# Spectra of the long-convolution filters from even and odd lags, and a rescheduled first stage

## The edit

Positions are sorted by parity (`parity`): the first 128 rows of a filter are its even lags, the others its odd lags. The cosine and sine tables cover 128 frequencies, and the other 128 are kept in mirrored order, where the even and the odd part are subtracted instead of added (`join_lags`, on VectorE). So the matmuls of the spectra are half as many, ScalarE copies the odd parts alone, and VectorE makes two sums and two differences for each filter. The sums of absolute values are made as 128 columns instead of 512. The low parts of row tiles 0 to 11 move from VectorE to GpSimd. A sixth ring buffer comes in at piece 21, the stages of the filters lie on other ticks, pair products begin at tick 21 instead of 24 and cover more of the ticks, the second raw weight tile is asked for after piece 14 instead of 16, and the last filter weights (`w3`) are read in two transfers after the small rows have landed instead of in four at once.

```diff
@@ -157,13 +164,16 @@
     t = np.arange(L)[:, None].astype(np.float64)
     theta = np.pi * (2 * np.arange(L)[None, :] + 1) / (2 * L)
     tau = np.arange(P)[:, None].astype(np.float64) - (L - 1) / 2
+    parity = np.concatenate([np.arange(0, L, 2), np.arange(1, L, 2)])
+    mirrored = np.concatenate([theta[:, :P], theta[:, :P - 1:-1]], axis=1)
 
     def pairs(cos, sin):
         return np.stack([cos.reshape(-1, 2, P), sin.reshape(-1, 2, P)], axis=2).reshape(-1, 4, P)
 
-    lag = pairs(np.cos(t * theta), np.sin(t * theta)).reshape(2, P, 4 * P).transpose(1, 0, 2)
-    centred = pairs(np.cos(tau * theta), np.sin(tau * theta))
-    c["lag"] = np.ascontiguousarray(lag.reshape(P, 2 * 4 * P)).astype(f32)
+    angle = (t * theta[:, :P])[parity]
+    lag = np.concatenate([np.cos(angle), np.sin(angle)], axis=1).reshape(2, P, 2 * P).transpose(1, 0, 2)
+    centred = pairs(np.cos(tau * mirrored), np.sin(tau * mirrored))
+    c["lag"] = np.ascontiguousarray(lag.reshape(P, 2 * 2 * P)).astype(f32)
     c["fwd"] = np.ascontiguousarray(centred.reshape(P, 4 * P)).astype(f32)
     c["inv"] = np.ascontiguousarray(centred.transpose(2, 1, 0).reshape(P, 4 * P) / L).astype(f32)
 
...
@@ -480,22 +516,23 @@
         bias.unsqueeze(1).to_broadcast([P, vecs, 8]), ALU.add).then_inc(s.ada_stored, 1)
 
 
-FILTER_TICK = (1, 6, 11, 16)
-STAGE_TICK = (0, 2, 3, 4)
+FILTER_TICKS = ((1, 2, 3, 4), (5, 7, 8, 9), (10, 12, 13, 14), (15, 16, 17, 18))
+LOWS_AFTER = {1: 0, 3: 1}
 SQUARE_TICK = 7
-SPLIT_HIGH = {20: 0, 26: 1}
-SPLIT_LOW = {21: 0, 26: 1}
+SPLIT_HIGH = {19: 0, 23: 1}
+SPLIT_LOW = {20: 0, 24: 1}
 SHIFT_TICK = {14: 0, 19: 1, 25: 2}
-PAIR_TICK = {24 + n: [(i, 2 * (n % 4)), (i, 2 * (n % 4) + 1)] for n in range(7) for i in (n // 4,)}
-PAIR_REST = [(1, 6), (1, 7)] + [(i, k) for k in range(8, 12) for i in range(2)]
+PAIR_TICK = {21 + n: [(n // 4, 2 * (n % 4)), (n // 4, 2 * (n % 4) + 1)] for n in range(8)}
+PAIR_TICK.update({29: [(0, 8), (0, 9)], 30: [(0, 10), (0, 11)]})
+PAIR_REST = [(1, k) for k in range(8, 12)]
 SCALE_TICK = {11: (0, 1), 12: (2, 3), 13: (4, 5), 15: (6, 7), 17: (8, 9), 18: (10, 11), 20: (12, 13), 21: (14, 15)}
 
 
 def filter_stage(tick):
 
-    for f, first in enumerate(FILTER_TICK):
-        if tick - first in STAGE_TICK:
-            return f, STAGE_TICK.index(tick - first)
+    for f, ticks in enumerate(FILTER_TICKS):
+        if tick in ticks:
+            return f, ticks.index(tick)
     return None
 
 
...
@@ -522,16 +559,19 @@
         sp.dma_start(b.rows[:], g.rows).then_inc(s.rows_in, 16)
         sp.dma_start(b.mlpw[:], g.mlpw).then_inc(s.rows_in, 16)
         for p in range(ADA_PIECES):
-            if p >= ADA_RING:
-                sp.wait_ge(s.ada_pe_used, p - ADA_RING + 1)
-            sp.dma_start(b.ada_ring[p % ADA_RING], g.ada_first[p].rearrange("p (h k n) -> p h k n", h=2, k=2)).then_inc(
-                s.ring_landed[p % ADA_RING], 16)
+            if p == LATE_PIECE:
+                sp.wait_ge(s.flt_sd, 11)
+                sp.wait_ge(s.flt_abs, 16)
+            elif p >= ADA_RING:
+                sp.wait_ge(s.ada_pe_used, ring_before(p) + 1)
+            sp.dma_start(b.ada_ring[ring_slot(p)], g.ada_first[p].rearrange("p (h k n) -> p h k n", h=2, k=2)).then_inc(
+                ring_in(s, ring_slot(p))[0], 16)
             if p == 2:
                 sp.dma_start(b.lag[:], g.lag.rearrange("p (a c) -> p a c", a=2)).then_inc(s.core_in, 16)
                 sp.dma_start(b.sink[:], g.ev_sink.to_broadcast((P, HEADS))).then_inc(s.core_in, 16)
-            if p == 12:
+            if p == RAW_TICK[0]:
                 load_raw(sp, b, s, 0, l0_weights(g, 0), (KT, P))
-            if p == 16:
+            if p == RAW_TICK[1]:
                 load_raw(sp, b, s, 1, l0_weights(g, 1), (KT, P))
         sp.wait_ge(s.core_in, 32)
         for i in (2, 3):
...
@@ -539,27 +579,31 @@
 
     @blk.gpsimd
     def _(pool):
+        pool.wait_ge(s.rows_in, 48)
         for o in range(2):
-            for side in range(2):
-                pool.dma_start(b.w3[o][64 * side:64 * side + 64, :],
-                               g.hy_w3[0, :, 2048 * o + BW * side:2048 * o + BW * side + BW]).then_inc(s.flt_in, 16)
+            pool.dma_start(b.w3[o][:], g.w3[o]).then_inc(s.flt_in, 16)
         pool.dma_start(b.decay[:], g.decay.rearrange("p (a c) -> p a c", a=2)).then_inc(s.flt_in, 16)
 
-        def bias_row(f):
-            if f > 0:
-                pool.wait_ge(s.flt_sd, 3 * f)
-            pool.dma_start(b.hybias[:], g.hy_bias[:, f // 2, 512 * (f % 2):512 * (f % 2) + 512]).then_inc(s.flt_in, 16)
-
-        bias_row(0)
+        bias = g.hy_bias.rearrange("a o (c j n) -> j a (o c) n", c=2, j=4)
+        for j in range(4):
+            pool.dma_start(b.hybias[32 * j:32 * j + 1], bias[j]).then_inc(s.flt_in, 16)
         for q in range(4):
             pool.wait_ge(s.ada_pe_used, 2 + q)
             pool.dma_start(b.hT[:, 4 * q:4 * q + 4, :], g.hT[:, 4 * q:4 * q + 4, :]).then_inc(s.x_in, 16)
+        def low_parts(j):
+
+            for k in range(4 * j, 4 * j + 4):
+                pool.wait_ge(s.norm_high, k + 1)
+                nc.gpsimd.tensor_tensor(b.xl[:, :, k, :], b.nu[:, k % 2, :].rearrange("p (v t) -> p v t", v=2),
+                                        b.xh[:, :, k, :].bitcast(F32), ALU.subtract).then_inc(s.norm_low, 1)
+
         for f in range(4):
             o, c = f // 2, f % 2
-            if f < 3:
-                bias_row(f + 1)
             pool.wait_ge(s.k_scaled, 4 * (f + 1))
             pool.dma_start(g.kf_d[o, c], b.kstage[:, f % 2]).then_inc(s.k_out, 16)
+            if f in LOWS_AFTER:
+                low_parts(LOWS_AFTER[f])
+        low_parts(2)
         pool.wait_ge(s.k_out, 64)
 
     @blk.tensor
...
@@ -615,29 +660,24 @@
             if stage == 1:
                 pe.wait_ge(s.flt_abs, 4 * f + 4)
                 for i in range(4):
-                    last = nc.tensor.matmul(ps[4][32 * i:32 * i + 32, :], b.ones[:, 0:32], b.flt_abs[:, i, :], start=True,
-                                            stop=True, skip_group_check=True)
+                    for j in range(4):
+                        last = nc.tensor.matmul(ps[4][32 * j:32 * j + 32, 0:P], b.ones[:, 0:32],
+                                                b.flt_abs[:, i, P * j:P * j + P], start=(i == 0), stop=(i == 3),
+                                                skip_group_check=True)
                 last.then_inc(s.flt_sum, 1)
             if stage == 2:
                 pe.wait_ge(s.row_kept, rows_kept("filter", f))
-                nc.tensor.matmul(ps[5][0:1, :], b.quads[:, 0:1], b.sabs[:], start=True, stop=True)
-                for i in range(4):
-                    last = nc.tensor.transpose(ps[4][:, P * i:P * i + P], b.sabs[:, P * i:P * i + P], b.ident)
-                last.then_inc(s.flt_sum, 1)
+                nc.tensor.transpose(ps[4][:, 0:P], b.sabs[:], b.ident).then_inc(s.flt_sum, 1)
                 pe.wait_ge(s.core_in, 32)
                 pe.wait_ge(s.flt_sd, 3 * f + 2)
-                for m in (1, 3):
-                    for h in range(2):
-                        last = nc.tensor.matmul(ps[2 + m // 2], b.lag[:, h, m * P:(m + 1) * P], b.flt_d[:, h, :],
-                                                start=(h == 0), stop=(h == 1))
-                    last.then_inc(s.k_mm, 1)
+                for odd in range(2):
+                    nc.tensor.matmul(ps[2 + odd], b.lag[:, odd, P:2 * P], b.flt_d[:, odd, :], start=True,
+                                     stop=True).then_inc(s.k_mm, 1)
             if stage == 3:
                 pe.wait_ge(s.flt_sd, 3 * f + 3)
-                for m in (0, 2):
-                    for h in range(2):
-                        last = nc.tensor.matmul(ps[4 + m // 2], b.lag[:, h, m * P:(m + 1) * P], b.flt_s[:, h, :],
-                                                start=(h == 0), stop=(h == 1))
-                    last.then_inc(s.k_mm, 1)
+                for odd in range(2):
+                    nc.tensor.matmul(ps[4 + odd], b.lag[:, odd, 0:P], b.flt_s[:, odd, :], start=True,
+                                     stop=True).then_inc(s.k_mm, 1)
 
         pe.wait_ge(s.cond_ready, 2)
         for tick in range(ADA_PIECES):
...
@@ -691,14 +731,12 @@
         for side in range(2):
             a.activation(b.mlp2[64 * side:64 * side + 64, :], b.mlp0[:], ACT.Sin).then_inc(s.curved, 1)
 
-        def keep_spectra(f, parts):
-
-            for m in parts:
-                act.wait_ge(s.k_mm, 4 * f + (m // 2 + 1 if m % 2 else 2 + m // 2 + 1))
-                if f >= 2:
-                    act.wait_ge(s.k_out, 16 * f)
-                a.activation(b.kstage[:, f % 2, m, :], ps[2 + m // 2 if m % 2 else 4 + m // 2], ACT.Copy).then_inc(
-                    s.k_scaled, 1)
+        def keep_odd(f, cosine):
+
+            act.wait_ge(s.k_mm, 4 * f + 2 + 2 * cosine)
+            if f >= 2:
+                act.wait_ge(s.k_out, 16 * f)
```

(90 more changed lines are left out.)

## What the kernel has to compute

```python
def _hyena_filters(L, w1, b1, f1, w2, b2, f2, w3):      # L = 256
    pos = jnp.arange(L, dtype=F32)
    t = pos / max(L - 1, 1)
    bands = jnp.linspace(1e-4, HYENA_BANDS - 1, HYENA_BANDS, dtype=F32)
    ang = (2.0 * math.pi / L) * pos[:, None] * bands[None, :]
    z = jnp.concatenate([t[:, None], jnp.cos(ang), -jnp.sin(ang)], axis=-1)
    h = jnp.sin(f1.astype(F32) * (z @ w1.astype(F32) + b1.astype(F32)))
    h = jnp.sin(f2.astype(F32) * (h @ w2.astype(F32) + b2.astype(F32)))
    h = (h @ w3.astype(F32)).reshape(L, HYENA_ORDER, 2, B_WIDTH)
    deltas = jnp.linspace(DECAY_MAX, DECAY_MIN, B_WIDTH, dtype=F32)
    return h * jnp.exp(-t[:, None] * deltas[None, :])[:, None, None, :]

def _long_conv(u, h):
    L = u.shape[1]
    k = jnp.concatenate([h[:, 0], jnp.zeros_like(h[:1, 0]), h[:0:-1, 1]], axis=0)
    k = k / jnp.sum(jnp.abs(k), axis=0, keepdims=True)
    uf = jnp.fft.rfft(u.astype(F32), n=2 * L, axis=1)
    kf = jnp.fft.rfft(k, n=2 * L, axis=0)
    return jnp.fft.irfft(uf * kf[None], n=2 * L, axis=1)[:, :L]

# in reference(), for every layer i:
sh_l, sc_l, g_l = jnp.split((jax.nn.silu(c) @ ada_w[i] + ada_b[i])[:, None, :], 3, axis=-1)
sh_c, sc_c, g_c = jnp.split(jax.nn.silu(c_ctx) @ ada_w[i] + ada_b[i], 3, axis=-1)
u_lat = _rmsnorm(h_lat, norm_g[i]) * (1.0 + sc_l) + sh_l
u_ctx = _rmsnorm(h_ctx, norm_g[i]) * (1.0 + sc_c) + sh_c
```

## Where the time went without the edit

| what | value |
|---|---|
| median of three runs | 1432.78 us (1431.95 to 1433.59) |
| the profiled execution | 1431.57 us, span 1429.8 us |
| PE / DVE / ACT / POOL busy | 1396.0 / 1038.1 / 567.5 / 365.9 us |
| PE busy as a share of the span | 98% |
| modulation pieces (L582, 256 matmuls) | 36.2 us busy, idle before them 13.3 us, of it 9.5 us until a piece had landed |
| HBM traffic | 256.62 MB read, 13.90 MB written |

### Profiler output for the unedited kernel

The page is one execution under the profiler, slowest core; times in us unless marked ns, Lnnn a source line. Parts: engine busy times, 40 slices in busy tenths (PEclk is TensorE's granted clock), DMA queues, the critical chain, the costliest instruction groups (busy, mean ns, idle before and its releaser), DMA issues.

```text
span 1429.8 us, 18244 instructions
## 1 busy us (share of the span) xinstructions
PE 1396.0 (98%) x7208; PEld 1131.6 (79%) x7208; DVE 1038.1 (73%) x1242; ACT 567.5 (40%) x826; POOL 365.9 (26%) x337
## 2 busy tenths in 40 slices
PE   5999999999999999999999999999999999999998
PEld 1335888888888888888888888888988878899987
DVE  3394999999999878789888755555635677677554
ACT  2554222222123333443433421114435666666432
POOL 1000443443443021112120333442100155432000
PEclk9999999999999999999999999999999999999999
DMA  9998547455555464436465866651424442323674
GB/s 343 407 371 338 193 147 235 158 183 164 191 170 168 152 230 147 159 125 213 141 227 181 327 212 220 229 180 63 162 89 147 148 148 89 118 96 112 217 258 144
DMA packets 62213, 271.71 MB, mean 190 GB/s; under 512 B 6624, under 2 KB 12720, under 8 KB 42288
## 3 DMA queue, kind: packets, MB, share of 16 engines
q1 hardware_dynamic: 41952, 192.93, 38.6%
q0 software_dynamic: 20176, 77.61, 16.7%
HBM read 256.62 MB, written 13.90 MB: 189 GB/s over the span
## 4 chain that ended last, share of the span: by engine, by line
PE 87%; DVE 6%; DMA 3%; ACT 2%; issue 2%; POOL 0%; SPq 0%; ACTq 0%; DVEq 0%
PE banks L1082 17%; PE banks L1083 17%; PE banks L1086 17%; DMA ada_ring<-in_ada_first 2%; PE banks L2300 2%; PE banks L2301 2%; PE banks L2306 2%; PE banks L2050 2%; PE banks L2047 2%; PE banks L2053 2%; PE banks L1280 2%; PE banks L2325 2%; DVE wl L1030 1%; PE banks L582 1%; PE banks L2463 1%
## 5 line engine op out<-in xcount | busy, mean ns | idle before, releaser
L1082 PE MATMUL banks<-xh,wh 128*128 128x512 f32 (+1 forms) x1280 | 465.6, 372 | 0.0
L1083 PE MATMUL banks<-xl,wh 128*128 128x512 f32 (+1 forms) x1280 | 461.0, 368 | 0.0
L1030 DVE TENSOR_TENSOR wl<-raw,wh 128x2048 fp32r<-128x2048 f32 (+1 forms) x125 | 284.5, 2276 | 103.0 <-ACT wh L1024 103.0
L1024 ACT ACTIVATE wh<-raw 128x2048 fp32r<-128x2048 f32 (+1 forms) x125 | 236.8, 1894 | 231.4 <-PE banks L1086 126.4
L1082 PEld LDWEIGHTS banks<-xh,wh 128*128 128x128 f32 x1280 | 241.1, 188 | 45.6 <-issue 5.7
L1086 PE MATMUL banks<-xh,wl 128*128 128x512 f32 (+1 forms) x1280 | 275.9, 368 | 0.0
L1083 PEld LDWEIGHTS banks<-xl,wh 128*128 128x128 f32 x1280 | 241.3, 188 | 39.5 <-issue 0.2
L1086 PEld LDWEIGHTS banks<-xh,wl 128*128 128x128 f32 x1280 | 224.1, 189 | 39.9
L440 POOL DMA_DIRECT2D ada_w<-in_ada_rest x128 | 69.9, 546 | 473.8 <-DVE ada_acc L429 310.5
L417 DVE SCALAR_TENSOR_TENSOR ada_acc<-ada_w,cond,ada_acc 128x1024 f32<-128x1024 f32 x120 | 167.9, 1399 | 3.9 <-DMA ada_w<-in_ada_rest 1.7
L429 DVE SCALAR_TENSOR_TENSOR ada_acc<-ada_w,cond,ada_acc 128x1024 f32<-128x1024 f32 x90 | 131.4, 1460 | 0.0
(11 more groups left out here) (397 smaller groups left out, 2127.3 us busy)
## 6 DMA issues: line engine op xcount, KB each, us to landing
ada_w<-in_ada_rest POOLq DMA_DIRECT2D x128, 512.0 KB, 4.2
raw<-in_ev_tiles SPq DMA_DIRECT2D x52, 1024.0 KB, 6.5
ada_ring<-in_ada_first SPq DMA_DIRECT2D x32, 1024.0 KB, 12.9
raw<-in_out_tiles SPq DMA_DIRECT2D x16, 1024.0 KB, 6.9
raw<-in_od_wide SPq DMA_DIRECT2D x16, 1024.0 KB, 4.9
raw<-in_od_gates SPq DMA_DIRECT2D x16, 1024.0 KB, 4.9
raw<-in_out_wide SPq DMA_DIRECT2D x16, 1024.0 KB, 5.8
hT<-in_hT POOLq DMA_DIRECT2D x4, 1024.0 KB, 11.7
```

The costliest lines, as they stand in the source:

```text
L1024: nc.scalar.activation(b.wh[:, t % 2, 0:width], b.raw[:, t % 2, 0:width], ACT.Copy).then_inc(s.hi_done, 1)
L1030: nc.vector.tensor_tensor(b.wl[:, t % 2, 0:width], b.raw[:, t % 2, 0:width], b.wh[:, t % 2, 0:width].bitcast(F32), ALU.subtract).then_inc( ...
L1082: nc.tensor.matmul(out, wh[:, k, :], b.xh[:, seg, k, :], start=(k == 0), stop=False)
L1083: nc.tensor.matmul(out, wh[:, k, :], b.xl[:, seg, k, :], start=False, stop=False)
```

## A guess before measuring

Transfers were taken to bound the first stage, up to about 139 us: 3.1 us from the sag and 1 to 1.5 us behind the last piece, together about 4.5 us, gave 1428.3 us, range 1423.5 to 1432.5.

## On the chip

The kernel needs nearly the same time, 0.47% more.

The changed kernel takes 1440.09 us (median of six runs, 1439.11 to 1441.48) against 1433.26 us for the kernel before, measured beside it: a ratio of 1.0047, with a 95% interval of 1.0037 to 1.0057. It is slower by 6.8 us. The profiled executions differ by 7.5 us of span, 1437.3 against 1429.8 us.

The account below looks back on a forecast made before the run.

Parts of the forecast that it names:

- halving the spectra's matmuls frees about 14.5 us of TensorE: First stage: the spectra's matmuls take 14.7 and 14.4 us; halving them was to free TensorE of about 14.5 us.
- this lets TensorE hand buffers back sooner: First stage, ring: TensorE, busy with spectra, freed buffers late before a 10.85 us wait; freed, it returns them sooner.
- the sixth buffer does the same: First stage, ring: a sixth buffer was also to help against late buffers; no size of its own was given.
- the transfers bound what can be won: First stage: data moves nearly as fast as it can, 410 GB/s at DMA share 0.99, so transfers limit the gain.
- their sag is worth 3.1 us: First stage, 100 to 110 us: flow sags from 410 to 283 GB/s; removing that was to win 3.1 us.
- The 10.85 us read as a wait: First stage, right behind the sag: the chain was said to wait 10.85 us for a piece of the ring.
- 1 to 1.5 us are won behind the last piece: From 127.83 to 138.81 us: six pair products move ahead of the last piece, counted as 1 to 1.5 us won.
- an earlier start comes out whole at the end: Behind the first stage TensorE is always busy, so time won there should shorten the kernel by the full amount.
- The way to the other side: First stage: VectorE, at 9.79 of 10 us, makes TensorE wait in order; about 1436 us; slower had chance 0.12.
- Moving 8 us of low parts to GpSimd: First stage: VectorE gives up 8 us of low parts, gains 11 us of joins, and stays as full as before.

## Looking back

### Why the prediction was wrong: the pair products were asked for before VectorE had made what they need

The prediction was 1428.3 us, faster by about 4.5; the kernel takes 1440.09 us, slower by 6.8. The main cause is that the pair products were moved three ticks forward, to where their operands were not made yet. TensorE works through its ticks in order, and in tick 21 it met a pair product whose scaled rows VectorE finished only at 108.1 us. It had used piece 21 at 97.10 and stood idle for 10.03 us, in which it could have used pieces 22 to 24 and given their buffers back. With the pair products alone put back to tick 24 the kernel took 1434.07 us, not to be told from the kernel before (ratio 1.0002, 0.9992 to 1.0011). With the products left early, but the scaling of the last rows and the split of the first weight tile moved ahead of a row split on VectorE and ScalarE, it took 1432.43 us (0.9986, 0.9974 to 0.9997), and the idle time was 2.99 us. A smaller cost is that of the low parts on GpSimd: 2.3 us with the products early, and up to 4.5 us with them late. With both put back the kernel took 1429.54 us (0.9975, 0.9966 to 0.9984), so the rest of the change, taken together, was a gain: the halved spectra with their joins, the sixth buffer and the other new places.

- That halving the spectra's matmuls frees about 14.5 us of TensorE was right in kind and nearly in size: 29.1 us became 16.2.
- That this lets TensorE hand buffers back sooner is the step that failed. TensorE was ahead at first: it had used piece 21 at 98.2 us, where the kernel before was done with it at about 105. The last piece it had used 9.28 us later than the kernel before (137.11 against 127.83 us). But free time on TensorE turns into earlier buffers only if the next instruction in its order can run, and the next one waited for VectorE. Against the 12.9 us that were freed stand 10.0 us of idle time there, and 4.6 us (3.8 at one time) before the filter matmuls, which now need the joins on VectorE where they used to need copies on ScalarE. From 60 to 150 us TensorE waited 18.3 us in all, 3.5 us before.
- That the sixth buffer does the same isn't borne out either. Its load had to wait for the filters, SyncE stood 10.2 us before it up to 87.8 us, and the flow fell to 53 GB/s from 88 to 90 us. No wait of TensorE for a piece followed, so no cost of it shows; no run changed it alone.
- That the transfers bound what can be won, and that their sag is worth 3.1 us, was not borne out. The 10.85 us read as a wait is the time of that transfer; TensorE stood idle for it 1.05 us. In the changed kernel the sag came back elsewhere and larger, 281 GB/s from 80 to 90 us and 227 GB/s from 110 to 120. With the early products and the GpSimd low parts both taken back the kernel won about 3.6 us, near the 4.5 forecast, but with a sag to 304 GB/s from 80 to 90 us and with 12.2 us in which TensorE waited for VectorE and ScalarE and none for a piece. So that the size is near is luck: the waits that are left there are for VectorE and ScalarE, not for transfers.
- That 1 to 1.5 us are won behind the last piece was near, at 1.9 us (9.3 us from the last piece to the hand-over instead of 11.25). But the six products moved ahead of it were put at nothing there. They are some 4.7 us of TensorE, an estimate from 1.58 us for two, in a stretch where TensorE, and not the transfers, set the pace.
- That an earlier start comes out whole at the end held in the other direction, 7.34 us at the hand-over being 7.5 us of the span, and with both put back (2.2 us and 2.1 us). It did not hold with the pair products alone put back: there the hand-over came 1.4 us earlier and the span was 0.2 us longer than before (1430.0 against 1429.8 us).
- The way to the other side was seen and priced too low. It said that TensorE would wait for VectorE in order and gave 1436 us, from some 3 us of net work more on VectorE. The price was not mainly the added work but the three ticks: the rows are ready between 105.5 and 108.2 us in the kernel before, the changed one and each one that keeps the order of VectorE, and what counts is how many pieces TensorE has behind it by then. The trace of before showed this: its last scaling began at 104.9 us, so TensorE, once freed, would wait for it.
- Moving 8 us of low parts to GpSimd was counted as relief for VectorE. It was none: with them alone put back on VectorE the kernel took 1437.82 us, 2.3 us less than the changed one. Splitting four row tiles is a loop of shift, high part and low part over two buffers; with 1.27 us for the low part it takes 1.64 us a tile (the high parts of tiles start at 99.67 and 101.31), and VectorE stands idle 0.95 us in each round while its later work waits behind it.

The clock took its share too. The granted clock was 0.53 from 100 to 110 us, which holds most of the idle time, and 0.79 from 110 to 120 behind it, and the first products ran 0.43 us apart instead of 0.23, which is TensorE at 1.2 GHz and then at 2.4. The Trainium skill, "TensorE: Matmul & The Clock Gate", Part 1, says that the gate throttles an idle array and is released by activity; this trace agrees, with 0.43 us behind the idle time and 0.23 us from 114.5 us on.

### What to carry to other kernels

When work is moved earlier on an engine that runs in order, look up when each of its operands is finished and what stands behind it in that engine's queue: a wait that is too early holds up everything behind it, here the buffers of a ring, and costs the time to the operand (here 10.03 us), not the time of the work that was added. Time freed on an engine is worth something only where its next instruction can start. An operation moved to a slower engine inside a loop over two buffers can set the pace of the loop, however idle that engine is (here 1283 ns on GpSimd against 692 on VectorE).

### What the runs showed of the hardware

A VectorE operation of 128x8 elements took 1.23 us (`ada` L892, at 102.11) where the same operation took 0.17 us at 69.14. GpSimd was making a low part at that moment:

```profile
102.06 1.27 POOL L597 TENSOR_TENSOR xl<-nu,xh 128x512 fp32r<-128x512 f32 x1 [0.36 <-DVE xh L909]
```

It ran from 102.06 to 103.33, and the small operation ended at 103.34. The same pair shows with the products alone put back (1.23 us beside a low part from 100.65) and with the order mended (1.25 us beside one from 108.07); with the low parts on VectorE it took 0.17 us. A copy on VectorE (`xh` L909) took 1.36 us instead of 0.43 beside the low part that ran from 97.15. The Trainium skill, "SBUF — State Buffer", on the two separate sides of SBUF, says that VectorE and GpSimd share a port pair, that a VectorE operation with two inputs in SBUF needs it against a GpSimd operation that reads SBUF, and that the loser is blocked for the whole instruction. The small operation's row agrees: it has two inputs in SBUF and ended with GpSimd's. The copy has one input, and ended 0.29 us behind the low part beside it (98.73 against 98.44 us).
